# Weight loads for the output projection: released two by two by the score tiles, not all by the sample request's score pass

**Profile.** The page is one execution under the profiler, slowest core; times in us unless marked ns, Lnnn a source line. Parts: engine busy times, 40 slices in busy tenths (PEclk is TensorE's granted clock), DMA queues, the critical chain, the costliest instruction groups (busy, mean ns, idle before and its releaser), DMA issues.

```text
span 1059.2 us, 16505 instructions; the slowest of 8 cores (1045.9 to 1059.2 us)
## 1 busy us (share of the span) xinstructions
PE 1032.2 (97%) x6803; PEld 984.0 (93%) x6803; DVE 660.2 (62%) x1244; ACT 352.7 (33%) x656; POOL 56.6 (5%) x53
## 2 busy tenths in 40 slices
PE   5999999999999999999999999999999899999997
PEld 5999999999999999999999999998993468999997
DVE  4898677676766767677676767769867752201114
ACT  5752241413324132241412324137253435200014
POOL 0000000000000000000000000010356300000000
PEclk9999999999999999999999999999999998999999
DMA  8202121111212011121111212023647400999970
GB/s 206 80 21 60 41 80 30 56 36 43 78 41 72 23 56 50 41 80 31 50 41 41 80 40 71 14 81 118 207 131 188 160 1 1 285 293 298 290 231 21
DMA packets 38895, 99.75 MB, mean 94 GB/s; under 512 B 4770, under 2 KB 8498, under 8 KB 37891
## 3 DMA queue, kind: packets, MB, share of 16 engines
q1 hardware_dynamic: 35876, 92.30, 29.6%
q0 software_dynamic: 1712, 4.80, 1.5%
q10 hardware_dynamic: 1232, 1.60, 0.6%
HBM read 97.86 MB, written 0.82 MB: 93 GB/s over the span
## 4 chain that ended last, share of the span: by engine, by line
PE 83%; DMA 8%; DVE 5%; issue 1%; POOL 1%; ACT 1%; ACTq 0%; DVEq 0%; SPq 0%; POOLq 0%
PE ps L505 21%; PE ps L504 21%; PE ps L506 21%; PE ps L991 7%; PE ps L1001 4%; DMA tN<-in_cache,rows_at 3%; DMA tT<-in_cacheT,rowsT_at 3%; DMA h<-in_xT 2%; PE ps L957 2%; PE ps L926 1%; PE ps L1040 1%; PE ps L843 1%; PE ps L888 1%; DVE n_lo L1526 1%; PE ps L916 1%
## 5 line engine op out<-in xcount | busy, mean ns | idle before, releaser
L504 PE MATMUL ps<-n_hi,blo 128*128 128x292 f32 (+1 forms) x656 | 206.9, 315 | 11.6 <-DVE n_lo L1792 9.7
L506 PE MATMUL ps<-n_hi,bhi 128*128 128x292 f32 (+1 forms) x656 | 205.6, 313 | 0.0
L505 PE MATMUL ps<-n_lo,bhi 128*128 128x292 f32 (+1 forms) x656 | 205.5, 313 | 0.0
L506 PE MATMUL ps<-H,bhi 128*128 128x368 f32 (+1 forms) x528 | 168.7, 319 | 0.0
L505 PE MATMUL ps<-L,bhi 128*128 128x368 f32 (+1 forms) x528 | 168.6, 319 | 0.0
L504 PE MATMUL ps<-H,blo 128*128 128x368 f32 (+1 forms) x528 | 167.8, 318 | 0.5 <-issue 0.5
L1643 DVE SCALAR_TENSOR_TENSOR h<-ps,h 128x368 f32<-128x368 f32 (+1 forms) x240 | 118.4, 510 | 48.6 <-PE ps L506 48.6
L504 PEld LDWEIGHTS ps<-n_hi,blo 128*128 128x128 f32 x656 | 123.7, 189 | 13.3 <-issue 10.9
L1088 ACT ACTIVATE bhi<-raw 128x512 fp32r<-128x512 f32 x132 | 82.4, 626 | 153.3 <-PE ps L506 151.2
L505 PEld LDWEIGHTS ps<-n_lo,bhi 128*128 128x128 f32 x656 | 124.0, 189 | 0.2
L506 PEld LDWEIGHTS ps<-n_hi,bhi 128*128 128x128 f32 x656 | 124.1, 189 | 0.0
(11 more groups left out here) (252 smaller groups left out, 1451.9 us busy)
## 6 DMA issues: line engine op xcount, KB each, us to landing
raw<-in_ffw SPq DMA_DIRECT2D x132, 256.0 KB, 2.9
winc<-in_stream SPq DMA_DIRECT2D x48, 512.0 KB, 5.8
ring_z<-in_stream SPq DMA_DIRECT2D x36, 512.0 KB, 6.0
winc<-in_winc SPq DMA_DIRECT2D x4, 1024.0 KB, 16.2
winq<-in_winq SPq DMA_DIRECT2D x1, 1536.0 KB, 8.1
h<-in_xT ACTq DMA_DIRECT2D x4, 368.0 KB, 7.3
h<-in_xT SPq DMA_DIRECT2D x1, 1472.0 KB, 11.4
h<-in_xT SPq DMA_DIRECT2D x1, 1168.0 KB, 17.3
```

The lines of the kernel that those rows point to most:

```text
L504: nc.tensor.matmul(out, w_l, x_h, start=first, stop=False, skip_group_check=onto)
L505: nc.tensor.matmul(out, w_h, x_l, start=False, stop=False, skip_group_check=onto)
L506: return nc.tensor.matmul(out, w_h, x_h, start=False, stop=last, skip_group_check=onto)
```

**Old kernel.**

- median of 3 runs: 1062.67 us (1059.21 to 1100.44)
- the profiled execution: 1061.04 us
- its span on the slowest core (core 1): 1059.2 us
- spans of the cores: 1045.9 (core 7) to 1059.2 us
- busy on core 1: TensorE, VectorE, ScalarE, GpSimd: 1032.2, 660.2, 352.7, 56.6 us
- DMA traffic of core 1: 99.75 MB, mean 94 GB/s

**Task.**

```python
def layer(h, p, prm, q_pos, attend, conv_hist):
    h = h + 0.5 * swiglu(rmsnorm(h, prm['g_ff1']), prm['w1_gate'], prm['w1_up'], prm['w1_down'])
    mix, ckv, kpe, conv_state = token_mix(rmsnorm(h, prm['g_mix']), prm, q_pos, attend, conv_hist)
    h = h + mix
    h = h + 0.5 * swiglu(rmsnorm(h, prm['g_ff2']), prm['w2_gate'], prm['w2_up'], prm['w2_down'])
    gate = jax.nn.sigmoid(rmsnorm(h, prm['g_ple']) @ prm['w_pg'] + prm['b_pg'])
    h = h + gate * (p @ prm['w_pp'])
    return h, ckv, kpe, conv_state

def sample_attention(q_nope, q_pe, q_pos, ckv_all, kpe_all, w_uk, w_uv):
    q_abs = jnp.einsum('bthn,rhn->bthr', q_nope, w_uk)
    s = (jnp.einsum('bthr,bsr->bhts', q_abs, ckv_all)
         + jnp.einsum('bthp,bsp->bhts', q_pe, kpe_all))
    ...
    pr = jax.nn.softmax(s, axis=-1).astype(ckv_all.dtype)
    o_lat = jnp.einsum('bhts,bsr->bthr', pr, ckv_all)
    return jnp.einsum('bthr,rhv->bthv', o_lat, w_uv).reshape(B, T, H * V_HEAD)
```

**Change tried.** The first fourteen loads of the ring no longer hang on the transposed pages' arrival alone (loads 0 to 7) or on `ss_ready` (8 to 13). Loads 2i and 2i+1 wait for as many prompt score tiles as `RING_AT[i]` says. Loads 0 to 7 keep their older waits besides. The loads after them, and every other engine's program, are as they were.

```diff
@@ -101,6 +101,7 @@
 RING_W, RING_Z = 8, 6
 RING = RING_W + RING_Z
+RING_AT = (1, 3, 4, 5, 6, 7, 8)
 UNITS = [("wo", o) for o in range(KC)]
@@ -419,9 +420,8 @@
                 if n == 0:
                     for x in range(IN_FLIGHT):
                         sp.wait_ge(tT_in[x], 16 * (N_PAGES // IN_FLIGHT))
-            elif n < RING:
-
-                sp.wait_ge(ss_ready, 1)
+            if n < RING:
+                sp.wait_ge(s_ready, RING_AT[n // 2])
             else:
                 sp.wait_ge(unit_used, n - RING + 1)
             sp.dma_start(ring[n % RING], stream[n]).then_inc(ring_in[n % RING], 16)
```

**After the run.** The kernel needs nearly the same time, 0.48% less.

| | before | changed |
|---|---|---|
| median of 34 runs | 1061.26 us | 1056.95 us |
| ratio, with its 95% interval | | 0.9952 [0.9929, 0.9974] |
| the profiled execution | 1061.04 us | 1054.95 us |
| its span, slowest core | 1059.2 us (core 1) | 1053.2 us (core 2) |

The change makes the kernel faster by 0.48%, about 5 us (interval 3 to 8 us). It was forecast as about 10 us. The medians are of all 34 runs of each kernel; the ratio and its interval leave out those in which one die (four cores) held a lower clock and the time was some per cent longer.

The account below looks back on a forecast made before the run. TensorE was taken to bound this stretch, with one wait on DMA. The slowest core's span of 1049.5 us plus the 2 us by which time exceeds span gave 1052 us, range 1048 to 1060.

Parts of the forecast that it names:

- The wait vanishes, as the pages are in long before TensorE comes: Before the request's value product: ten row pages in by about 827 us, TensorE there at 839.6, so 4.29 us idle vanishes.
- The wait costs more than itself: From the value product on, core 1: of 11.3 us behind core 3, 4.3 are the wait, 7 the slower clock after.
- Every core then needs 208.3 us from the product on: From value product to end: without the wait every core takes core 3's 208.3 us, so core 1 ends near 1048.
- The slowest core ends near 1049.5 us: End of the kernel's span: slowest core near 1049.5 us against 1059.2, a gain of about 10 us, 0.9%.
- The weights are not late: At the projection: the last score tile, at 879.9 us before, comes 7 to 10 us earlier, so weights arrive in time.

**Why the gain came, and why only half of what was forecast.**

The cause of the gain is shown. Before the change, weight loads for the later stages ran beside the gathers of the last cached row pages: on the slowest core GpSimd waited up to 6.2 us for one page, and the ten pages took 35.3 us to ask for, against 23.5 us on the slowest core after the change. TensorE idled 2.3 to 4.3 us ahead of the request's value product on six of eight cores. Where it had waited, the product ran at a lower clock, 9.2 to 10.2 us instead of 7.57. After the change no core waited more than 0.5 us and all took 7.5 to 7.6. The mean core ended 4.35 us earlier, and the wait (2.84 us) and the product (1.56 us) make it up. With the wait alone put back in the changed kernel, by holding two pages back, the mean core lost 3.6 us waiting and 1.6 us in the product, and the kernel's median lay 2 to 4 us above the kernel before's, with ranges that overlap. With all fourteen loads sent in one burst behind the pages the product kept its 7.57 us beside DMA engines that were 95% busy, so it is the wait and not the loads that goes with the slow product. Of the clock gate, the Trainium skill ("TensorE: Matmul & The Clock Gate", Part 1) says that its two states give TensorE 1.2 or 2.4 GHz. The traces of the kernel before and of the changed one agree from the value product to the projection, with stretches at 0.50 and 1.00 and mixtures only where the clock changes within a stretch. In the experiments other stages stood at 0.81, on one core from 100 to 700 us.

Point by point:

- **The wait vanishes, as the pages are in long before TensorE comes.** Right that it vanishes, but the pages' time came out near by luck. The estimate was ten pages at 2.2 us each from 805 us on, in by 827 us. On the slowest core after the change the first was asked for at 800.5 us, the first four took 14.5 us and the other six 1.5 us each, up to 824.0 us. Nor did every core have much to spare: on another the last page was asked for at 832.2 us, after a wait of 3.8 us behind the first pair of loads. With only the last six loads held back the wait vanished as well, and the ten pages were asked for within 24.3 us; with all fourteen sent at once behind the pages it vanished too. What counts is that the second batch stays behind the pages, not the spreading. The Trainium skill ("DMA: Bandwidth & Descriptors", Queues, rings and completion order) says that each DMA engine takes turns between the queues that have work, packet by packet. The gathers' pace is in keeping with it: up to 6.2 us of waiting for a page beside the weight loads, against 0.3 to 0.8 us for the last six pages without them. No run here shows the turns themselves.
- **The wait costs more than itself.** Right in kind, wrong in size, and this is the term of the sum that failed. In the kernel before, the slowest core (core 1) took 11.3 us longer than core 3, which had not waited, from TensorE's arrival at the product to the end. The forecast gave 4.3 us to the wait and all of the other 7 to the slow clock behind it. Only 2.6 us of it is there, so what the change could take from this core was 6.9 us and not 11.3, and it would have ended at 1052.3 us. The other 4.5 us stand 30 us later, in the last heads and the projection (37.98 and 17.34 us against 35.94 and 14.89), behind a gap of 1.0 us in which TensorE waits for ScalarE. The change does not touch that gap. Core 2 has the same gap after the change, and its clock fell there in the same way. With the gap filled by an unneeded product the clock fell on none of 32 cores; with it open, on 11 of 56. Whether the wait for the pages makes this fall more frequent stays open: it struck 7 of 22 cores that had waited and 4 of 34 that had not.
- **Every core then needs 208.3 us from the product on.** Six of eight did, within 0.2 us. Core 2 needed 212.8 and core 4 needed 211.0, for that second fall.
- **The slowest core ends near 1049.5 us.** It ended at 1053.2, as the time is the slowest of eight and a loss on any core sets it. Core 2 had the second fall. Another core reached the product at 844.4 us, where the others came at 837.9 to 840.4, and ended at 1052.8, with no fall behind; part of its delay was an idle time of 2.38 us at 789.9 us, ahead of all that the change touches. Either of the two was enough to keep the gain near 6 us: without the fall on core 2 the slowest core would still have ended at 1052.8 us. The forecast had neither, as it took the cores' arrivals from the kernel before.
- **The weights are not late.** Right. No wait for a ring load appears, and the projection took 14.9 us on six of eight cores.

What stays open: how often each of these losses strikes the slowest core, and so how the 5 us divide over many runs. On the chip that ran the kernels side by side the change gave 1080.5 us (1077.4 to 1156.4) against 1085.2 us (1083.5 to 1088.6), and filling the gaps added nothing to it; but there the clock had not fallen in the heads even with the gaps open. Nor is that difference traced to the wait: in the one trace there that has the old order of loads, with the gaps filled, the four cores that set the time did not wait for pages. On another chip two variants without a wait, the burst behind the pages and the kernel with only the last six loads held back, took 1176.0 and 1174.5 us against 1175.0 us of the kernel before. That the forecast took 4.5 us of a second fall for a part of the wait's cost is shown in the profiled execution; that this fall, and not the late core, kept the measured gain small is not shown.

**What to carry to other kernels.**

Before costing a stall by comparing a core that had it with one that had not, cut both cores' ends into pieces at marks of the timeline: the difference of the totals belongs to the stall only where it stands next to it. Where the slowest of eight cores is timed, ask what the change takes from that core, and where the next one stands: here the mean core ended 4.35 us earlier and the slowest 6.0 us, and another core stood 0.4 us behind it for a loss of its own. And loads for a later stage that share DMA engines with gathers that an earlier one needs are best made to wait for the gathers; a wait on another engine's progress does this only as long as the gathers keep their pace.

**What the runs showed of the hardware that was not expected.**

A gap of only 1.0 us on TensorE, among value products of 64 columns, was followed by a clock of 0.50 for some 6 to 10 us on some cores and not at all on others, with the same program. Waits of 3.15 and 3.19 us ahead of the value product left the clock full on two cores (7.55 and 7.54 us), while one of 2.27 us on another was followed by a product that took 1.7 us longer. A matmul of 512 and one of 256 columns, in gaps of 1.0 and 0.4 us, moved nothing in time: the heads stayed at 35.94 us.
